# Differential attention: combining the two maps of a head while they are turned

## What was changed

This layer gets an attention of its own, which works head by head. The scores of both maps, the maxima and the exponentials stay as they were. VectorE makes the reciprocals of both maps' sums in one operation and from them one ratio per row, minus lambda times the first sum over the second. GpSimd multiplies the identity by that ratio, a diagonal matrix for each tile of 128 queries. TensorE turns the blocks by two products that add up in PSUM: the first map's block times the identity and the second map's times the diagonal. One copy, one value product and one scaling per head follow. The parameter `diff` and what hung on it leave the shared function. The diff, cut:

```diff
+        def paired_attention(q, k, v, o, scale, work):
+
+            widths = (P, SEQ)
+            at, total = (0, P), P + SEQ
+            tiles = [(t, kt) for t in range(T) for kt in range(t + 1)]
+            pT = work[1][:, 0:2 * total].rearrange("p (b c s) -> p b c s", b=2, c=len(tiles))
+            diag = work[1][:, 2 * total:2 * total + 2 * SEQ].rearrange("p (b t s) -> p b t s", b=2, t=T)
+            spare = 2 * total + 2 * SEQ
+            places = [work[0][:, n * total:(n + 1) * total] for n in range(5)] + [work[1][:, spare:spare + total]]
+            DEPTH, TURN, MIX = 3, 1, 2
+            nmax, sums, rs = (stat[:, a:a + 12].rearrange("p (b m t) -> p b m t", b=DEPTH, m=2) for a in (0, 12, 24))
+            ratio = stat[:, 40:44].rearrange("p (b t) -> p b t", b=2)
+            s_bank, p_bank, o_bank = ((6, 7), (0, 1)), (2, 3), (4, 5)
...
+                @block.tensor
+                def _(pe):
+                    for i in range(DIFF_HEADS + MIX):
+                        for x in {0: end["first_scores"], 1: end["second_scores"]}.get(i, ()):
+                            pe.wait_ge(*x)
+                        if i < DIFF_HEADS:
+                            if i >= 2:
+                                pe.wait_ge(s_out.sem, s_out.at(2 * T * (i - 1)))
+                            for t in range(T):
+                                for m in range(2):
+                                    last = pe.matmul(bank(s_bank[i % 2][m])[:, at[t]:at[t] + widths[t]], q(2 * i + m, t), k(2 * i + m)[:, 0:widths[t]], start=True, stop=True)
+                            last.then_inc(s_mm.up(), 1)
+                        if i >= MIX:
+                            hd = i - MIX
+                            pe.wait_ge(pT_ready.sem, pT_ready.at(hd + 1))
+                            if hd >= 2:
+                                pe.wait_ge(o_out.sem, o_out.at(hd - 1))
+                            for c, (t, kt) in enumerate(tiles):
+                                last = pe.matmul(bank(o_bank[hd % 2])[:, t * P:(t + 1) * P], pT[:, hd % 2, c, :], v(hd, kt), start=(kt == 0), stop=(kt == t))
+                            last.then_inc(o_mm.up(), 1)
+                        if TURN <= i < DIFF_HEADS + TURN:
+                            hd = i - TURN
+                            for x in end["first_turns"] if hd == 0 else ():
+                                pe.wait_ge(*x)
+                            if hd >= 2:
+                                pe.wait_ge(pT_ready.sem, pT_ready.at(hd - 1))
+                            pe.wait_ge(p_ready.sem, p_ready.at(2 * T * (hd + 1)))
+                            pe.wait_ge(diag_ready.sem, diag_ready.at(hd + 1))
+                            for c, (t, kt) in enumerate(tiles):
+                                pe.matmul(bank(p_bank[hd % 2])[:, c * P:(c + 1) * P], scores(hd, 0)[:, c * P:(c + 1) * P], ident[:], start=True, stop=False)
+                                last = pe.matmul(bank(p_bank[hd % 2])[:, c * P:(c + 1) * P], scores(hd, 1)[:, c * P:(c + 1) * P], diag[:, hd % 2, t, :], start=False, stop=True)
+                            last.then_inc(p_mm.up(), 1)
+
+                @block.gpsimd
+                def _(pool):
+                    for hd in range(DIFF_HEADS):
+                        pool.wait_ge(ratio_ready.sem, ratio_ready.at(hd + 1))
+                        if hd >= 2:
+                            pool.wait_ge(p_mm.sem, p_mm.at(hd - 1))
+                        one = ident[:].rearrange("p (o s) -> p o s", o=1).broadcast_to([P, T, P])
+                        c = ratio[:, hd % 2, :].rearrange("p (t o) -> p t o", o=1).broadcast_to([P, T, P])
+                        pool.tensor_tensor(diag[:, hd % 2], one, c, ALU.mult).then_inc(diag_ready.up(), 1)
...
+                    def maxima(hd):
+                        dve.wait_ge(s_mm.sem, s_mm.at(hd + 1))
+                        if hd >= DEPTH:
+                            dve.wait_ge(p_mm.sem, p_mm.at(hd - DEPTH + 1))
+                        for m in range(2):
+                            for t in range(T):
+                                c = slice(at[t], at[t] + widths[t])
+                                dve.tensor_tensor_reduce(scores(hd, m)[:, c], bank(s_bank[hd % 2][m])[:, c], mask[:, t, 0:widths[t]], -scale, -MASKED, ALU.add, ALU.min,
+                                                         accum_out=nmax[:, hd % DEPTH, m, t:t + 1]).then_inc(s_out.up(), 1)
+
+                    def ratios(hd):
+                        b = hd % DEPTH
+                        dve.wait_ge(p_ready.sem, p_ready.at(2 * T * (hd + 1)))
+                        link(dve, "dve_step", dve.reciprocal(rs[:, b], sums[:, b]))
+                        if hd >= 2:
+                            dve.wait_ge(diag_ready.sem, diag_ready.at(hd - 1))
+                        dve.scalar_tensor_tensor(ratio[:, hd % 2, :], rs[:, b, 1, :], nlam[:], sums[:, b, 0, :], ALU.mult, ALU.mult).then_inc(ratio_ready.up(), 1)
+
+                    def outputs(hd):
+                        dve.wait_ge(o_mm.sem, o_mm.at(hd + 1))
+                        for t in range(T):
+                            ins = dve.tensor_scalar(o(hd, t), bank(o_bank[hd % 2])[:, t * P:(t + 1) * P], rs[:, hd % DEPTH, 0, t:t + 1], None, ALU.mult)
+                        ins.then_inc(o_out.up(), 1)
+
+                    def statistics(hd):
+                        dve.wait_ge(o_out.sem, o_out.at(hd + 1))
+                        for t in range(T):
+                            dve.bn_stats(head_bn[:, 8 * t + hd, :], o(hd, t)).then_inc(counted.up(), 1)
+
+                    for i in range(DIFF_HEADS + 2):
+                        if i < DIFF_HEADS:
+                            maxima(i)
+                        if 1 <= i <= DIFF_HEADS:
+                            ratios(i - 1)
+                        if i >= 2:
+                            outputs(i - 2)
+                        if i >= 3:
+                            statistics(i - 3)
+                    statistics(DIFF_HEADS - 1)
+
+                @block.scalar
+                def _(act):
+                    def exps(hd, m):
+                        for t in range(T):
+                            act.wait_ge(s_out.sem, s_out.at(2 * T * hd + T * m + t + 1))
+                            if hd >= DEPTH and m == 0 and t == 0:
+                                act.wait_ge(o_out.sem, o_out.at(hd - DEPTH + 1))
+                            x = scores(hd, m)[:, at[t]:at[t] + widths[t]]
+                            act.activation(x, x, ACT.Exp, bias=nmax[:, hd % DEPTH, m, t:t + 1], scale=-1.0, accum_out=sums[:, hd % DEPTH, m, t:t + 1]).then_inc(p_ready.up(), 1)
+
+                    def turned(hd):
+                        act.wait_ge(p_mm.sem, p_mm.at(hd + 1))
+                        if hd >= 2:
+                            act.wait_ge(o_mm.sem, o_mm.at(hd - 1))
+                        act.copy(pT[:, hd % 2], bank(p_bank[hd % 2])[:, 0:total].rearrange("p (c s) -> p c s", c=len(tiles))).then_inc(pT_ready.up(), 1)
+
+                    for i in range(DIFF_HEADS + 1):
+                        if i < DIFF_HEADS:
+                            exps(i, 0)
+                        if i:
+                            turned(i - 1)
+                        if i < DIFF_HEADS:
+                            exps(i, 1)
...
-                            if diff and m % 2:
-                                link(dve, "dve_step", dve.tensor_scalar(rs[:, b, :], rs[:, b, :], nlam[:], None, ALU.mult))
...
                                 x, r = bank(o_bank[m % 2])[:, t * dv:(t + 1) * dv], rs[:, b, t:t + 1]
-                                if diff and m % 2:
-                                    ins = dve.scalar_tensor_tensor(o(m, t), x, r, o(m, t), ALU.mult, ALU.add)
-                                else:
-                                    ins = dve.tensor_scalar(o(m, t), x, r, None, ALU.mult)
+                                ins = dve.tensor_scalar(o(m, t), x, r, None, ALU.mult)
...
-            attention(16, lambda m, t: [fm(6)[hs(m), m // 2, t * P:(t + 1) * P]], lambda m: [fm(7)[hs(m), m // 2, :]],
-                      lambda m, kt: tok(4)[:, kt, (m // 2) * P:(m // 2 + 1) * P], P, lambda m, t: o[:, t, (m // 2) * P:(m // 2 + 1) * P],
-                      HD ** -0.5, True, (blk(8), blk(9)), diff=True, halves=True)
+            paired_attention(lambda m, t: fm(6)[hs(m), m // 2, t * P:(t + 1) * P], lambda m: fm(7)[hs(m), m // 2, :],
+                             lambda hd, kt: tok(4)[:, kt, hd * P:(hd + 1) * P], lambda hd, t: o[:, t, hd * P:(hd + 1) * P], HD ** -0.5, (blk(8), blk(9)))
```

More of the change, by code:

```diff
@@ L43 @@
 HEADS, HD = 16, 64
+DIFF_HEADS = 8
 ALPHA = 4.0 ** 0.25
@@ L941, in project_features, with scores, _ @@
             return finish
-        def attention(maps, q, k, v, dv, o, scale, masked, work, diff=False, halves=False):
+        def paired_attention(q, k, v, o, scale, work):
[10 more added lines that the diff above has]
+            s_bank, p_bank, o_bank = ((6, 7), (0, 1)), (2, 3), (4, 5)
```

(28 more changed lines are left out.)

## The computation

```python
def differential_attention(x, cos, sin, w_in, lam, subln_g, w_out, lambda_init):
    ...
    def block(args):
        ...
        s = jnp.einsum('bqhcd,bkhcd->bhcqk', q_blk, k).astype(jnp.float32)
        p = jax.nn.softmax(jnp.where(allowed, s, -jnp.inf), axis=-1)
        p_diff = p[:, :, 0] - lam_full * p[:, :, 1]
        return jnp.einsum('bhqk,bkhe->bqhe', p_diff.astype(v.dtype), v)

    o = from_blocks(lax.map(block, (to_blocks(q, Q_BLOCK), jnp.arange(seq // Q_BLOCK))))
    o = rms_norm_2(o, subln_g) * (1.0 - lambda_init)
    return o.reshape(bsz, seq, h * 2 * d) @ w_out
```

## Baseline

| | |
|---|---|
| median of three runs | 1701.95 us (1698.22 to 1703.22) |
| profiled execution, span | 1698.5 us |
| TensorE busy | 1658.8 us (98%) |
| VectorE busy | 907.2 us (53%) |
| ScalarE busy | 698.0 us (41%) |
| GpSimd busy | 5.0 us, 6 instructions |
| first mask addition of this layer's attention starts | 890.87 us from the span's start |
| last statistics of its heads end | 918.35 us |

### Its profile

One profiled execution on the slowest core, in us unless ns is written; L12 is line 12 of the kernel. 1 busy time (PEld: TensorE's weight loads), 2 busy tenths in 40 slices (PEclk: granted clock), 3 DMA queues, 4 the chain that ended last, 5 costly groups with the idle time before them and its releaser, 6 DMA issues.

```text
span 1698.5 us, 30157 instructions
## 1 busy us (share of the span) xinstructions
PE 1658.8 (98%) x12820; PEld 1291.2 (76%) x12820; DVE 907.2 (53%) x1942; ACT 698.0 (41%) x1347; POOL 5.0 (0%) x6
## 2 busy tenths in 40 slices
PE   9999999999999999999999999999989999999996
PEld 8889999787698699999887986555546798655553
DVE  6676656644466456568658774232136876523213
ACT  5576444422343345455557553111123655311111
POOL 0000000000000000000000000000000000000000
PEclk9999999999999999999999999999999999999998
DMA  8613453433200554434451555999992355599995
GB/s 340 248 75 150 164 208 139 156 110 138 89 3 28 211 185 177 195 130 178 188 198 45 197 198 202 428 425 422 427 414 84 105 197 196 217 425 426 422 426 236
DMA packets 36443, 373.80 MB, mean 220 GB/s; under 512 B 7232, under 2 KB 8384, under 8 KB 11728
## 3 DMA queue, kind: packets, MB, share of 16 engines
q1 hardware_dynamic: 33216, 366.18, 54.1%
q10 hardware_dynamic: 3088, 5.61, 1.0%
HBM read 370.73 MB, written 1.05 MB: 219 GB/s over the span
## 4 chain that ended last, share of the span: by engine, by line
PE 89%; DVE 5%; DMA 3%; ACT 1%; issue 1%; DVEq 0%; SPq 0%; ACTq 0%
PE ps L655 41%; PE ps L2357 12%; PE ps L2380 6%; PE ps L879 3%; DMA ring<-in_w_moe 3%; PE ps L2343 2%; PE ps L1000 2%; PE ps L2369 2%; PE ps L1536 2%; PE ps L1780 2%; PE ps L1749 2%; PE ps L981 1%; PE ps L432 1%; PE ps L2845 1%; PE ps L1763 1%; PE ps L2411 1%
## 5 line engine op out<-in xcount | busy, mean ns | idle before, releaser
L655 PE MATMUL ps<-ffn_x_h,ffn_w 128*128 128x256 f32 x1408 | 257.4, 283 | 0.2
L2357 PE MATMUL ps<-ring,expert_inputs 128*64 128x256 f32 x2048 | 235.1, 382 | 0.5 <-DMA ring<-in_w_moe 0.3
L655 PEld LDWEIGHTS ps<-ffn_x_h,ffn_w 128*128 128x128 f32 x1408 | 221.3, 192 | 1.5 <-DVE ffn_x_l L494 0.5
L647 ACT CAST w_h<-ring 128x512 fp32r<-128x512 f32 x240 | 149.3, 624 | 138.1 <-PE ps L655 130.1
L650 DVE TENSOR_TENSOR w_l<-ring,w_h 128x512 fp32r<-128x512 f32 x240 | 164.2, 690 | 66.0 <-ACT w_h L647 62.0
L655 PE MATMUL ps<-ffn_x_l,ffn_w 128*128 128x256 f32 x704 | 199.2, 283 | 0.0
L2357 PEld LDWEIGHTS ps<-ring,expert_inputs 128*64 128x64 f32 x2048 | 141.3, 137 | 69.8 <-DMA ring<-in_w_moe 0.7
L650 DVE TENSOR_TENSOR ffn_w<-ring,ffn_w 128x1024 fp32r<-128x1024 f32 x132 | 155.8, 1221 | 20.8 <-ACT ffn_w L647 20.8
L655 PE MATMUL ps<-w_h,x_h 128*128 128x512 f32 x384 | 150.1, 391 | 0.0
L655 PE MATMUL ps<-w_h,x_l 128*128 128x512 f32 x384 | 149.5, 389 | 0.0
L655 PE MATMUL ps<-w_l,x_h 128*128 128x512 f32 x384 | 149.4, 389 | 0.0
(11 more groups left out here) (374 smaller groups left out, 2662.0 us busy)
## 6 DMA issues: line engine op xcount, KB each, us to landing
ring<-in_w_moe SPq DMA_DIRECT2D x64, 2048.0 KB, 14.6
ring<-in_w_proj SPq DMA_DIRECT2D x37, 2048.0 KB, 7.9
ring<-in_w_ffn SPq DMA_DIRECT2D x22, 3072.0 KB, 10.0
ring<-in_w_moe SPq DMA_DIRECT2D x64, 1024.0 KB, 15.4
ring<-in_w_b_in SPq DMA_DIRECT2D x1, 2496.0 KB, 18.3
ring<-in_w_lora SPq DMA_DIRECT2D x1, 2048.0 KB, 8.1
rows<-in_ln_g SPq DMA_DIRECT2D x4, 512.0 KB, 3.5
rows<-in_ln_b SPq DMA_DIRECT2D x4, 512.0 KB, 5.2
```

The source lines that it names most:

```text
L647: act.copy(high, x).then_inc(ready.up(), 1)
L655: last = pe.matmul(out, a[x], b[y], start=start and n == 0, stop=stop and n == 2, skip_group_check=True)
L2357: last = pe.matmul(bank(0)[g * SLOTS_E:(g + 1) * SLOTS_E, 0:2 * P], x[:, k, e * SLOTS_E:(e + 1) * SLOTS_E], wg[:, g, k, :], start=(k == 0) ...
```

## On the chip

The edit cost 0.89% of the run time.

The changed kernel takes 1715.53 us, the median of six launches (five lie from 1710.09 to 1717.47 us; the sixth took 7287.85 us, for a reason that is not known, and stays out of the ratio), against 1699.91 us for the kernel before, timed beside it: ratio 1.0089, 95% interval 1.0075 to 1.0103. It is 15.6 us slower. The profiled execution took 1712.05 us, with a span of 1710.2 us.

A forecast was written before the change was run, and what follows sets the result against it. The prediction took a serial chain through the engines' queues to bound each head: 4.7 us against 3.1, 1.6 us more, 12.8 us for eight heads, added in full to about 1714.5 us. Range 1707 to 1723; chance of slower 0.83.

The forecast's parts named there:

- engine load alone: Attention heads of this layer: if only engine load counted, TensorE would set about 2.85 us a head.
- The chain: Per head, scores, maxima, reciprocal and ratio, diagonal and turn run in series through the queues: 4.7 us against 3.1.
- The term sized too small: TensorE's turn of a head: twelve turning passes at about 0.11 us each, 1.35 us.
- The price of the diagonal: GpSimd's diagonal, 256 of the elements of which 1024 took 2.39 us: about 0.6 us, with signals 0.75.
- The total: Over this layer's attention, 1.6 us more a head, 12.8 us for eight heads.
- the upper end of the range: Up to 1723 us, if gaps lower TensorE's granted clock or GpSimd is slower on broadcast operands.
- The gaps of each head: TensorE's gaps of almost 2 us a head could lower its granted clock.
- the loss adds in full: Weights ahead are already loaded and stages behind start from the stretch's end, so all 12.8 us reach the total time.
- The opposite case: Diagonal ready before TensorE finishes scores and values: 2.85 us a head, about 1700 us; chances: within 0.3% 0.10, faster 0.07.
- free VectorE: VectorE loses one reciprocal and two output operations a head, about 0.7 us.

## Looking back

### Why the prediction was right

The main cause: the new loop puts the work of a head into one serial chain through four engines, 4.86 us long, where before the engines worked side by side at about 3 us a head. The products that turn a head wait for its diagonal, the diagonal for the ratio, the ratio stands behind the next head's maxima, these wait for that head's scores, and the scores after those stand behind the turn. With the turn merely moved one head later in the queues, the same instructions took 1701.9 us instead of 1715.5, against 1699.1 us for the kernel before.

- The prediction said that engine load alone would allow 2.85 us a head and does not decide. That was right. TensorE was busy 3.30 us and VectorE 2.42 us of each 4.86 us. The Trainium skill, page "TensorE: Matmul & The Clock Gate", section "Step-by-step: what each phase is for", says that TensorE pulls weight loads ahead but keeps the products in program order. The trace agrees: the scores of the next head begin at 905.21 us, after the last pair of turning products at 904.89, though their operands and their PSUM banks had been free a pass earlier.
- The chain was priced step by step at 4.7 us. Measured in the head from 902.95 to 907.81 us: diagonal with its signals 0.75 (0.75 was said); turning products until the scores begin 1.51 (1.35); scores until the maxima begin 0.97 (1.05); four maxima 1.12 (1.08); reciprocals, ratio and the signal to GpSimd 0.51 (0.47). The sum is 4.86 us. The term sized too small is the turn: six pairs of passes at 0.22 us would be 1.32, but the first pair, after an idle time, took 0.30 us to the next, and the last 0.32 us to the scores. With the ratio moved ahead of the maxima in VectorE's queue, scores and maxima left the chain and a head took 4.28 us, the length of the next chain, through ScalarE's copy and exponentials.
- The price of the diagonal was scaled from an operation of 1024 elements that took 2.39 us, and came out as about 0.6 us; it took 0.612 us for 256. The Trainium skill, page "GPSIMD Engine Reference", section "Elementwise — side-by-side cycle accounting", gives about 2.6 cycles an element; an estimate from it at that page's 1.2 GHz is 0.55 us. The trace is a little above it. Making the diagonal twice lengthened a head by 0.70 us where the clock held, so it lies on the path with its whole length. (That kernel took 1727.28 us, more than eight times 0.70 explains; in other heads the clock fell.)
- The total said 12.8 us more, eight heads times 1.6; the stretch grew by 15.6. Between the first and the last diagonal lie seven passes, not eight: 6.36 us, five of 4.86 and 4.28, together 34.94 us (891.73 to 926.67). Before, from the first to the last head's step with minus lambda, the seven took 20.69 us, 2.96 us each and not 3.1, for the last two were shorter:

```profile
896.20 0.23 DVE L1032 TENSOR_SCALAR stat<-stat,nlam 128x2 f32<-128x2 f32 x1
...
916.89 0.23 DVE L1032 TENSOR_SCALAR stat<-stat,nlam 128x2 f32<-128x2 f32 x1
```

So 14.25 of the 15.6 us were lost in the seven passes, 1.9 us in each of the five middle ones where 1.6 was said, and 1.35 us ahead of them and behind. Of the 14.25, 1.5 us are a clock that fell once; a lower clock had been put at the upper end of the range. With idle products put in to keep TensorE busy ahead of the first turn, the clock stayed at 1.00 and the first pass took 4.87 us, so that fall belongs to the 3.15 us that TensorE stood idle for the first diagonal. The gaps of each head, on which the prediction had put it, measured 1.56 us and left the clock at 1.00.
- The forecast of 1714.5 us lies 1.0 us from the measured 1715.53, closer than its sum was. It added 12.8 us to a kernel before of about 1701.7 us; timed beside the changed kernel that one took 1699.91 us, which by luck hid most of the 2.8 us that the sum was short.
- That the loss adds in full was right: what follows the stretch took 780.2 us before and 778.3 us after, no more apart than launches differ. The reason given, that the weights ahead are already loaded, fits a DMA share of 0.01 or less in the stretch of either kernel; it was not tested.
- The opposite case, the chain overlapped and TensorE setting 2.85 us a head for about 1700 us, is what the turn one head later nearly brought: 1701.9 us, though at 3.39 us a head. The 2.85 were too low: TensorE was busy 3.17 us of each 3.39 there. For the rest it waited for ScalarE's copy, and ScalarE had waited for the outputs of the head three before. The change does free VectorE, whose busy time in the stretch fell from 24.89 to 19.55 us, 0.67 us a head (about 0.7 was said), but no order that was run made a faster kernel of it.

### What to carry to other kernels

When a change adds a hand-over between engines, write down each queue in program order and follow one item round: if the next item's first step stands behind this item's last step in any queue, a pass costs the sum of all steps, whatever the busy shares say. Work one item further ahead breaks the ring, but check each buffer on the way: held one item longer, its reuse can become the new wait, as it did here. A step moved to an idle engine is not free when the others stand waiting for it.

### What the runs showed of the hardware

TensorE's granted clock fell from 1.00 to 0.50, that is from 2.4 to 1.2 GHz, after a single idle time of 3.15 us (changed kernel) and in some passes after 2.25 us (diagonal made twice), in others not, and held at 1.00 in the changed kernel with idle times of 1.56 us in every middle pass. With the turn one head later it fell at the start of the stretch too (0.54 from 896 to 898 us), after idle times of only 0.79 and 1.44 us. So in these traces the length of one idle time does not tell whether the clock falls. At 0.50 a pair of turning products took 0.64 instead of 0.39 us. The Trainium skill, page "TensorE: Matmul & The Clock Gate", section "What's actually happening", describes these two levels and that the lower one is what an idle engine gets; the traces agree, in that each of these falls followed idle time. In the changed kernel the fall came only after work had begun again: the first turning products, at 892.49 us, still ran at the full rate (0.46 us a pair), those from 893.34 us on at the lower one. With the diagonal made twice it could come before: the first pair at 908.05 us took 0.77 us already.
